# An attention stage on eight cores: who splits the values, and when GpSimd adds the biases

## The chip, the cores and the metric

The kernel runs on the 8 cores of one Trainium2 chip. Each core computes 256 of the 2048 tokens from its own copy of the inputs and doesn't wait for the other cores. The metric is the device time of the slowest core, in microseconds (us), as the median over runs. An engine of a core runs its own list of instructions in order and is held only by the semaphore waits written into that list. PE is TensorE, DVE is VectorE, ACT is ScalarE, POOL is GpSimd and SP is SyncE, which here only issues transfers.

## The reference, cut to what matters

One layer of a diffusion backbone: a neighbourhood attention beside a long convolution, then a gated convolutional feed-forward part. The change lies in the attention:

```
def one_row(args):                       # one grid row of 64 queries
    r, q_r, qp_r = args
    kb, vb = the 8 rows of keys and values around r
    s_nb = einsum('bqhd,bkhd->bhqk', q_r, kb) * scale + bias      # relative positions
    s_nb = where(band_mask, s_nb, -inf)
    s_cx = einsum('bqhd,bchd->bhqc', qp_r, k_ctx) * scale         # 256 context keys
    probs = softmax(concatenate([s_nb, s_cx]))
    return probs[:n_nb] @ vb + probs[n_nb:] @ v_ctx
```

Everything is float32. The kernel gets that accuracy from a reduced type (fp32r) by splitting: a tensor x becomes x_hi, its rounded copy, and x_lo = x - x_hi. A product is three matmuls, hi*hi, hi*lo and lo*hi (`triple`, L1611).

## The kernel before, in words

The program is a row of phases, each with its own lists of instructions for the engines: filter, hyena input, hyena, local (projections, rotary), attention, merge, up, down. A phase starts when the one before it has ended on all engines of the core. The attention phase is `attention_phase`, L1558. It works on 8 heads times 2 tiles of 128 queries, 16 units (`UNITS`), and, ahead of them, on the two halo queries next to the core's own tokens, for all heads at once (16 rows).

**The splits.** ACT rounds the context keys kx, the queries q, the rotated queries q_rot, then four blocks of keys (128x832 each), and after them the values (128x4096 and 64x512) into their hi copies (L1773, L1775). DVE makes the low parts of kx, q, q_rot (`split_low`, L1826), then eight small copies that gather the halo queries (L1837), then the low parts of the four key blocks (L1826 again). These count up the semaphore `split_l`, to 7 in all. The low parts of the values are made by POOL (L1651), in two instructions that count up `v_split`.

**The biases.** POOL starts with memsets, waits for five constants, and adds the mask to the halo bias (L1646). Then it adds a mask to the bias of each unit (L1653), two buffers in turn. Before the sum of unit 2 it makes the two value splits. SP loads the bias of unit u+2 after DVE has made the logits of unit u (L1628).

**The order around them.** PE first computes the halo scores, one key block after the other, each behind its `split_l` (L1699). DVE then adds the halo bias and takes the maximum (L1874 to L1884). PE computes the scores of unit 0 only after that, since they use the same PSUM banks. The product of the halo with the values (L1717) needs `v_split`. From there the units run as a pipeline over PE, DVE and ACT.

The two lines of POOL that the change speaks of:

```
nc.gpsimd.tensor_tensor(v_lo[at, t, :], v_raw[at, t, :], v_hi[at, t, :].bitcast(F32), ALU.subtract).then_inc(v_split, 1)
nc.gpsimd.tensor_tensor(bias[:, u % 2, CTX:], bias[:, u % 2, CTX:], mask[:, u % TILES, :], ALU.add).then_inc(masked, 1)
```

In the trace v_lo and k_lo are both parts of the tile `kv_lo`, and v_raw and k_raw are parts of `kv`. The names in the trace carry the phase as a prefix (`att_k_hi`).

Of the kernel before, what the change touches and what calls it, by code (L numbers as in the profile page):

```python
# [15 lines left out]
F32 = mybir.dt.float32  # L16
F32R = mybir.dt.float32r
ALU = mybir.AluOpType
# [1539 lines left out]
def attention_phase(nc, core):  # L1558
# [7 lines left out]
    with ExitStack() as ctx:  # L1566
        sb, ps, sem, sems = scope(nc, ctx, "att")
        k_raw, k_lo = (t[:, 0:KH * WIN].rearrange("p (c t) -> p c t", t=WIN) for t in (core.raw["kv"], core.low["kv"]))
        v_raw, v_lo = (t[:, KH * WIN:].rearrange("p (t c) -> p t c", c=D_ATTN) for t in (core.raw["kv"], core.low["kv"]))
# [3 lines left out]
        v_hi = sb("v_hi", [P, KEY_TILES, D_ATTN], F32R)  # L1573
# [17 lines left out]
        zeroed, split_h, split_l, halo_q, halo_bias, masked = (sem(n) for n in ("zeroed", "split_h", "split_l", "halo_q", "halo_bias", "masked"))  # L1591
        scores, logits, neg_max, exp_done, inverse, normed = (sem(n) for n in ("scores", "logits", "neg_max", "exp_done", "inverse", "normed"))
        flip_a, flip_b, hi_a, hi_b, lo_a, lo_b = (sem(n) for n in ("flip_a", "flip_b", "hi_a", "hi_b", "lo_a", "lo_b"))
        pv, o_out, split_v, v_split = sem("pv"), sem("o_out"), sem("split_v"), sem("v_split")
# [7 lines left out]
        parts = [(core.raw["kx"], kx_hi, kx_lo, whole), (core.raw["q"], q_hi, q_lo, whole), (core.raw["q_rot"], qr_hi, qr_lo, whole)] + [  # L1602
            (k_raw, k_hi, k_lo, c) for c in range(KH)]
        K_SPLIT = len(parts) - KH

        value_parts = ((whole, slice(0, KEY_TILES - 1)), (slice(0, GRID_W), KEY_TILES - 1))

        def rows(h):
            return slice(HEAD_DIM * (h % 2), HEAD_DIM * (h % 2) + HEAD_DIM), h // 2
# [10 lines left out]
        @block.sync  # L1620
        def _(sp):
            for dst, src in ((bias_h[:, CTX:], "rpb_halo"), (mask_h[:, :], "mask_halo"), (mask[:, :, :], "mask"),
                             (own_head[:, :], "own_head"), (pick_side[:, :], "pick_side")):
                sp.dma_start(dst, d[src]).then_inc(const_in, 16)
            for u in range(UNITS):
                if u >= 2:
                    sp.wait_ge(logits, u - 1)
                sp.dma_start(bias[:, u % 2, CTX:], d["rpb"][u // TILES, u % TILES]).then_inc(bias_in[u % 2], 16)  # L1628
            for c in range(EARLY):
                sp.dma_start(core.early[:, c, :, :], d["w_merge"][c]).then_inc(early_in, 16)  # L1630
            sp.wait_ge(early_in, 16 * EARLY)

        @block.gpsimd
        def _(pool):
            pool.memset(bias[:, :, 0:CTX], 0.0)
            pool.memset(bias_h[:, 0:CTX], 0.0)
            pool.memset(qh_hi[:, :, :].bitcast(F32), 0.0)
            pool.memset(qh_lo[:, :, :].bitcast(F32), 0.0)
            pool.memset(e[:, :, EXT:], 0.0)

            for pt in (pt_hi, pt_lo):
                pool.memset(pt[:, :, 7, 0:P].bitcast(F32), 0.0)
                last = pool.memset(pt[:, :, 2, P:2 * P].bitcast(F32), 0.0)
            last.then_inc(zeroed, 1)
            pool.wait_ge(const_in, 16 * 5)
            nc.gpsimd.tensor_tensor(bias_h[:, CTX:], bias_h[:, CTX:], mask_h[:, :], ALU.add).then_inc(halo_bias, 1)  # L1646
            for u in range(UNITS):
                if u == 2:
                    for at, t in value_parts:
                        pool.wait_ge(split_v, 1)  # L1650
                        nc.gpsimd.tensor_tensor(v_lo[at, t, :], v_raw[at, t, :], v_hi[at, t, :].bitcast(F32), ALU.subtract).then_inc(v_split, 1)  # L1651
                pool.wait_ge(bias_in[u % 2], 16 * (u // 2) + 16)
                nc.gpsimd.tensor_tensor(bias[:, u % 2, CTX:], bias[:, u % 2, CTX:], mask[:, u % TILES, :], ALU.add).then_inc(masked, 1)  # L1653

# [167 lines left out]
        def _(dve):  # L1822
            def split_low(n):
                raw, hi, lo, c = parts[n]
                dve.wait_ge(split_h, n + 1)
                nc.vector.tensor_tensor(lo[:, c, :], raw[:, c, :], hi[:, c, :].bitcast(F32), ALU.subtract).then_inc(split_l, 1)  # L1826
# [6 lines left out]
            for odd in range(2):  # L1833
                at = rows(odd)[0]
# [3 lines left out]
            last.then_inc(halo_q, 1)  # L1838
            for n in range(K_SPLIT, len(parts)):
                split_low(n)  # L1840

            def softmax_logits(out, src, table, st, done, negated, n):

                nc.vector.tensor_tensor_reduce(out=out, in0=src, in1=table, scale=1.0, scalar=MASKED, op0=ALU.add, op1=ALU.max,
                                               accum_out=st[:, 0:1]).then_inc(done, 1)
                dve.wait_ge(done, n)
                return nc.vector.tensor_scalar(st[:, 1:2], st[:, 0:1], -1.0, None, ALU.mult).then_inc(negated, 1)
# [28 lines left out]
            for g in range(2):  # L1876
                at = ds(CTX + HALF_WIN * g, HALF_WIN)
# [683 lines left out]
```

## Time and profile before

| | |
|---|---|
| median of 3 runs | 1083.15 us (1082.39 to 1085.16) |
| profiled execution, device time | 1081.4 us |
| its span on the slowest core (core 3) | 1079.6 us |
| spans of the other cores | 1064.8 to 1077.1 us |
| busy on core 3: PE, DVE, POOL, ACT | 84%, 69%, 44%, 38% |

A row of a timeline gives the start in us from the start of the span, the duration in us, the engine, the line, the operation, output <- inputs, shapes and a count; behind it, in brackets, the idle time of the engine before it and what ended it. Consecutive instructions of one form are merged into a row with their count; the duration is then from the start of the first to the end of the last. The page of the profile is that of core 3. A matmul's row has its duration to the modelled end; the distance between the starts of two matmuls in a row is what one costs in a queue.

### The profile page before, as it was taken

How to read it: one execution, taken by the hardware profiler on the slowest of the kernel's cores; microseconds unless marked ns; L12 is line 12 of the kernel's file. 1: busy time of each engine (PE TensorE's matmuls, PEld its weight loads, DVE VectorE, ACT ScalarE, POOL GpSimd, SP SyncE). 2: the span in 40 equal slices, each digit the busy share in tenths (PEclk: the TensorE clock that was granted, in tenths of full speed). 3: DMA queues.
4: the chain of work that ended last, by engine and by line, in shares of the span. 5: the costliest groups of instructions: out<-in, count | busy, mean ns of one | idle time of the engine just before them, and what ended most of it. 6: DMA issues, size and time to landing. Idle time of an engine off the chain costs nothing. (4 is left out here: it accounts for less than half of the span.)

```text
span 1079.6 us, 13227 instructions; the slowest of 8 cores (1064.8 to 1079.6 us)
## 1 busy us (share of the span) xinstructions
PE 902.0 (84%) x5014; PEld 725.2 (67%) x5014; DVE 741.5 (69%) x1004; ACT 411.5 (38%) x677; POOL 471.6 (44%) x243
## 2 busy tenths in 40 slices
PE   5697489999995799997798983899678499997995
PEld 1131268878882566575797982388578399997995
DVE  5768696786845789994877877377582569877003
ACT  0469353332311332210533104155534366665332
POOL 0059581303000158782134005223355469886782
PEclk9899689999996899999898996689898799999998
DMA  6938620200006223222847871023253146665461
GB/s 181 294 132 227 214 78 1 78 1 1 1 1 173 97 79 116 79 78 59 292 130 205 247 233 50 22 67 105 98 156 102 56 148 185 179 188 161 147 186 39
DMA packets 54664, 131.87 MB, mean 122 GB/s; under 512 B 6269, under 2 KB 12037, under 8 KB 54535
## 3 DMA queue, kind: packets, MB, share of 16 engines
q1 hardware_dynamic: 49591, 119.22, 36.4%
q10 hardware_dynamic: 5010, 11.81, 3.5%
q8 instruction: 40, 0.66, 0.2%
q14 instruction: 23, 0.19, 0.1%
HBM read 122.48 MB, written 5.77 MB: 119 GB/s over the span
## 5 line engine op out<-in xcount | busy, mean ns | idle before, releaser
L1208 POOL TENSOR_TENSOR ring_w_lo<-ring_w_raw,ring_w_hi 128x1024 fp32r<-128x1024 f32 x80 | 194.4, 2438 | 78.9 <-ACT ring_w_hi L1203 78.3
L1203 ACT ACTIVATE ring_w_hi<-ring_w_raw 128x1024 fp32r<-128x1024 f32 x80 | 84.3, 1057 | 75.5 <-DMA ring_w_raw<-in_w_down 37.1
L134 PE MATMUL hyin_acc<-hyin_act_hi,hyin_w_hi 128*128 128x512 f32 x256 | 103.3, 403 | 7.3 <-DVE hyin_act_lo L758 6.3
L134 PE MATMUL up_acc<-ffn_hi,ring_w_hi 128*128 128x258 f32 x352 | 100.9, 287 | 6.4 <-DVE ffn_lo L2188 5.6
L135 PE MATMUL hyin_acc<-hyin_act_lo,hyin_w_hi 128*128 128x512 f32 x256 | 100.9, 394 | 0.0
L136 PE MATMUL hyin_acc<-hyin_act_hi,hyin_w_lo 128*128 128x512 f32 x256 | 100.9, 394 | 0.0
L136 PE MATMUL up_acc<-ffn_hi,ring_w_lo 128*128 128x258 f32 x352 | 100.1, 284 | 0.0
L135 PE MATMUL up_acc<-ffn_lo,ring_w_hi 128*128 128x258 f32 x352 | 100.1, 284 | 0.0
L979 PE MATMUL hy_own<-hy_x_own,hy_w_own 128*128 128x260 f32 x320 | 75.7, 392 | 5.8 <-DMA hy_w_own<-in_w_in 5.7
L979 PEld LDWEIGHTS hy_own<-hy_x_own,hy_w_own 128*128 128x128 f32 x320 | 62.2, 195 | 23.3 <-DMA hy_w_own<-in_w_in 7.5
L134 PEld LDWEIGHTS up_acc<-ffn_hi,ring_w_hi 128*128 128x128 f32 x352 | 67.4, 192 | 7.2 <-issue 6.0
L297 POOL TENSOR_TENSOR filt_ksum<-filt_ksum,filt_kabs 128x512 f32<-128x512 f32 x32 | 43.8, 1368 | 64.0 <-ACT filt_kabs L438 62.0
L135 PEld LDWEIGHTS up_acc<-ffn_lo,ring_w_hi 128*128 128x128 f32 x352 | 67.7, 192 | 0.0
L136 PEld LDWEIGHTS up_acc<-ffn_hi,ring_w_lo 128*128 128x128 f32 x352 | 67.2, 191 | 0.0
L134 PEld LDWEIGHTS hyin_acc<-hyin_act_hi,hyin_w_hi 128*128 128x128 f32 x256 | 48.8, 191 | 22.6 <-DVE hyin_act_lo L758 9.0
L638 POOL TENSOR_TENSOR hyin_xsum<-hyin_xsum,hyin_sq 128x512 f32<-128x512 f32 x21 | 27.1, 1292 | 82.1 <-ACT hyin_sq L711 80.6
L1208 POOL TENSOR_TENSOR loc_w_lo<-loc_w_raw,loc_w_hi 128x1024 fp32r<-128x1024 f32 x12 | 29.4, 2454 | 65.9 <-ACT loc_w_hi L1203 65.9
L1511 DVE SCALAR_TENSOR_TENSOR loc_wm_and_sum<-loc_wm_and_sum,cond 128x512 f32<-128x512 f32 x56 | 49.6, 885 | 12.2 <-DMA loc_wm_and_sum<-in_w_mod 7.7
L134 PE MATMUL down_acc<-hid_hi,ring_w_hi 128*128 128x256 f32 x176 | 50.9, 289 | 6.1 <-PEq L122 6.1
L135 PEld LDWEIGHTS hyin_acc<-hyin_act_lo,hyin_w_hi 128*128 128x128 f32 x256 | 48.8, 191 | 10.5 <-issue 0.7
L136 PEld LDWEIGHTS hyin_acc<-hyin_act_hi,hyin_w_lo 128*128 128x128 f32 x256 | 48.8, 190 | 10.4
L1121 DVE TENSOR_TENSOR hy_prod<-hy_spec_u,hy_spec_k 128x1024 f32<-128x1024 f32 x28 | 53.4, 1963 | 0.8
(393 smaller groups left out, 2558.2 us busy)
## 6 DMA issues: line engine op xcount, KB each, us to landing
ring_w_raw<-in_w_up SPq DMA_DIRECT2D x44, 512.0 KB, 3.6
loc_wm_and_sum<-in_w_mod SPq DMA_DIRECT2D x64, 256.0 KB, 3.9
ring_w_raw<-in_w_down SPq DMA_DIRECT2D x22, 512.0 KB, 3.6
hy_w_own<-in_w_in SPq DMA_DIRECT2D x20, 512.0 KB, 3.7
filt_wm<-in_w_mod SPq DMA_DIRECT2D x8, 1024.0 KB, 13.1
ring_w_raw<-in_w_merge SPq DMA_DIRECT2D x14, 512.0 KB, 3.6
hy_kc<-scratch_kc SPq DMA_DIRECT2D x9, 512.0 KB, 6.1
att_bias<-in_rpb SPq DMA_DIRECT2D x16, 288.0 KB, 2.8
```

The lines of the kernel that those rows point to most:

```text
L134: nc.tensor.matmul(out, w_hi, x_hi, start=first, stop=False)
L135: nc.tensor.matmul(out, w_hi, x_lo, start=False, stop=False)
L136: return nc.tensor.matmul(out, w_lo, x_hi, start=False, stop=last)
L297: nc.gpsimd.tensor_tensor(ksum[:, :], ksum[:, :], kabs[:, n % KABS, :], ALU.add).then_inc(ksum_done, 1)
L638: nc.gpsimd.tensor_tensor(xsum[:, :], xsum[:, :], sq[:, k % 2, :], ALU.add).then_inc(x_used, 1)
L979: last = nc.tensor.matmul(own[:, j % QB, 0:NQ], w_own[:, j % WQ, k, :], x_own[:, k, :], start=(k == 0), stop=(k == KD - 1))
L1121: tt(prod[:, i % 2, n, :], flat(us[:, a, :]), flat(ks[:, b, :]), ALU.mult).then_inc(prods, 1)
L1203: self.nc.scalar.activation(self.hi[:, slot, :, :], self.raw[:, slot, :, :] if there is None else there, ACT.Copy).then_inc(self.hi_done, 1)
L1208: self.nc.gpsimd.tensor_tensor(self.lo[:, slot, :, :], self.raw[:, slot, :, :] if there is None else there, self.hi[:, slot, :, :].bitcast ...
L1511: nc.vector.scalar_tensor_tensor(out, wm[:, n % WM, :], core.cond[:, kk, 0:1], out, ALU.mult, ALU.add).then_inc(mod_step, 1)
```

## The change

POOL gets a wait: it doesn't add the halo bias, nor any other, until all seven low parts of kx, q, q_rot and the keys are made. The two value splits leave POOL's list. DVE gets them, with the same operands, behind the four key blocks and ahead of the halo logits, each behind the wait for ACT's rounded values.

```
--- before.py
+++ after.py
@@ -1643,12 +1643,9 @@
                 last = pool.memset(pt[:, :, 2, P:2 * P].bitcast(F32), 0.0)
             last.then_inc(zeroed, 1)
             pool.wait_ge(const_in, 16 * 5)
+            pool.wait_ge(split_l, len(parts))
             nc.gpsimd.tensor_tensor(bias_h[:, CTX:], bias_h[:, CTX:], mask_h[:, :], ALU.add).then_inc(halo_bias, 1)
             for u in range(UNITS):
-                if u == 2:
-                    for at, t in value_parts:
-                        pool.wait_ge(split_v, 1)
-                        nc.gpsimd.tensor_tensor(v_lo[at, t, :], v_raw[at, t, :], v_hi[at, t, :].bitcast(F32), ALU.subtract).then_inc(v_split, 1)
                 pool.wait_ge(bias_in[u % 2], 16 * (u // 2) + 16)
                 nc.gpsimd.tensor_tensor(bias[:, u % 2, CTX:], bias[:, u % 2, CTX:], mask[:, u % TILES, :], ALU.add).then_inc(masked, 1)
@@ -1838,6 +1835,9 @@
             last.then_inc(halo_q, 1)
             for n in range(K_SPLIT, len(parts)):
                 split_low(n)
+            for at, t in value_parts:
+                dve.wait_ge(split_v, 1)
+                nc.vector.tensor_tensor(v_lo[at, t, :], v_raw[at, t, :], v_hi[at, t, :].bitcast(F32), ALU.subtract).then_inc(v_split, 1)
```

## Rows read from the trace of the kernel before

**Rows 1.** Spans and granted TensorE clock of the cores.
```profile
core 0: 1077.1 us, clock 0.921
core 3: 1079.6 us, clock 0.918
core 4: 1076.3 us, clock 0.920
```

**Rows 2.** Stretches of core 3: busy time (and count) by engine, PEclk, DMA share, GB/s.
```profile
667.00:676.40 9.40, 2.84 (x9) 1.10 (x9) 9.40 (x2) 0.18 (x1) 9.40 (x2) 0.50 0.00 0
676.40:683.60 7.20, 7.03 (x27) 3.32 (x27) 2.94 (x2) 0.00 (x0) 1.12 (x1) 0.63 0.00 0
...
688.70:701.00 12.30, 11.32 (x37) 4.16 (x38) 1.50 (x7) 1.59 (x7) 2.82 (x2) 0.59 0.15 46
701.00:771.00 70.00, 62.06 (x438) 55.60 (x438) 48.15 (x107) 33.75 (x73) 17.07 (x12) 0.93 0.22 67
```

**Rows 3.** Waits on core 3 from 650 to 692 us: total, times, longest.
```profile
PE att_s_ps L1612 <- DVE kv_lo L1826: 19.0, 2, 12.4
...
DVE att_e_h L1874 <- PE att_s_ps L1614: 4.3, 1, 4.3
```

**Rows 4.** Timeline of DVE on core 3, from the query splits to the halo logits.
```profile
659.12 1.23 DVE L1826 TENSOR_TENSOR q_rot_lo<-q_rot,att_qr_hi 128x1040 fp32r<-128x1040 f32 x1
...
661.02 4.66 DVE L1837 CAST att_qh_hi<-att_qr_hi 64x8 fp32r<-64x8 f32 x1
...
665.79 1.03 DVE L1826 TENSOR_TENSOR kv_lo<-kv,att_k_hi 128x832 fp32r<-128x832 f32 x1
...
683.64 0.41 DVE L1874 CUSTOM_DVE_ANT_0 att_e_h<-att_s_ps,att_bias_h 16x256 f32<-16x256 f32 x1 [4.29 <-PE att_s_ps L1614]
```

**Rows 5.** Key splits of cores 3 and 0: ns min/median/max, first and last start.
```profile
L1826 DVE TENSOR_TENSOR kv_lo<-kv,att_k_hi x4: 1012/1559/9658, 665.8 to 678.3; 128x832 fp32r<-128x832 f32 x4
...
L1826 DVE TENSOR_TENSOR kv_lo<-kv,att_k_hi x4: 1010/2576/12232, 661.3 to 678.5; 128x832 fp32r<-128x832 f32 x4
```

**Rows 6.** Timeline of POOL on core 3, the same stretch.
```profile
660.93 1.99 POOL L1646 TENSOR_TENSOR att_bias_h<-att_bias_h,att_mask_h 16x832 f32<-16x832 f32 x1 [2.83 <-DMA att_pick_side<-in_pick_side]
662.88 2.76 POOL L1653 TENSOR_TENSOR att_bias<-att_bias,att_mask 128x576 f32<-128x576 f32 x2
665.96 9.55 POOL L1651 TENSOR_TENSOR kv_lo<-kv,att_v_hi 128x4096 fp32r<-128x4096 f32 x1 [0.32 <-ACT att_v_hi L1775]
```

**Rows 7.** Timeline of ACT on core 3: rounding of keys and values.
```profile
658.62 3.24 ACT L1773 ACTIVATE att_k_hi<-kv 128x832 fp32r<-128x832 f32 x4
661.76 4.12 ACT L1775 ACTIVATE att_v_hi<-kv 128x4096 fp32r<-128x4096 f32 x2
```

**Rows 8.** Timeline of DVE on cores 0 and 5: the first key split.
```profile
661.32 4.14 DVE L1826 TENSOR_TENSOR kv_lo<-kv,att_k_hi 128x832 fp32r<-128x832 f32 x1
...
655.33 5.53 DVE L1826 TENSOR_TENSOR kv_lo<-kv,att_k_hi 128x832 fp32r<-128x832 f32 x1
```

**Rows 9.** Timeline of PE on core 3: halo scores, blocks 2 to 4, then unit 0.
```profile
676.45 0.39 PE L1612 MATMUL att_s_ps<-att_kx_hi,att_qh_hi 128*16 128x256 f32 x1 [6.60 <-DVE kv_lo L1826]
...
679.14 0.41 PE L1612 MATMUL att_s_ps<-att_kx_hi,att_qh_hi 128*16 128x256 f32 x1
...
681.82 0.28 PE L1612 MATMUL att_s_ps<-att_kx_hi,att_qh_hi 128*16 128x256 f32 x1
...
685.13 0.38 PE L1612 MATMUL att_s_ps<-att_kx_hi,att_q_hi 64*128 64x256 f32 x1 [1.66 <-DVE att_stat L1878]
```

**Rows 10.** Timeline of PE on core 3: halo values, and the merge phase's first matmuls.
```profile
691.16 0.63 PE L1613 MATMUL att_o_ps<-kv_lo,att_pth_hi 128*16 128x512 f32 x1
691.59 0.63 PE L1614 MATMUL att_o_ps<-att_v_hi,att_pth_lo 128*16 128x512 f32 x1
...
775.70 0.55 PE L134 MATMUL merge_acc<-merge_in_hi,ring_w_hi 128*128 128x258 f32 x1 [6.13 <-DVE merge_in_lo L2051]
776.05 0.42 PE L135 MATMUL merge_acc<-merge_in_lo,ring_w_hi 128*128 128x258 f32 x1
```

More of the change, by code:

```diff
@@ L1645, in _ @@
             pool.wait_ge(const_in, 16 * 5)
+            pool.wait_ge(split_l, len(parts))
             nc.gpsimd.tensor_tensor(bias_h[:, CTX:], bias_h[:, CTX:], mask_h[:, :], ALU.add).then_inc(halo_bias, 1)
             for u in range(UNITS):
[L1648 to L1651, printed above, removed]
                 pool.wait_ge(bias_in[u % 2], 16 * (u // 2) + 16)
@@ L1840, in _ @@
                 split_low(n)
+            for at, t in value_parts:
+                dve.wait_ge(split_v, 1)
+                nc.vector.tensor_tensor(v_lo[at, t, :], v_raw[at, t, :], v_hi[at, t, :].bitcast(F32), ALU.subtract).then_inc(v_split, 1)
             def softmax_logits(out, src, table, st, done, negated, n):
```

## The prediction, made before the changed kernel was run

> **What bounds the kernel now.** I read the spans of the cores first: core 3 ends last, at 1079.6 us, with cores 0 and 4 behind it by 2.5 and 3.3 us [rows 1]. The chain of waits on the page follows only the last matmuls of the down phase, so it says nothing of the attention; for that I took the waits of the stretch from 650 to 692 us, and then the timelines of DVE, POOL, ACT and PE side by side. PE waits 19.0 us for DVE's low parts of the keys, in two waits, and DVE then waits 4.3 us for the last halo scores [rows 3]. No engine does anything else of use there: from 667 to 676.4 us PE has 2.84 us of work and ACT 0.18, while DVE and POOL are both busy for the whole 9.4 us with two instructions each [rows 2]. So the stage is set by the chain key splits, halo scores, halo logits, scores of unit 0; what it loses ahead of the halo logits at 683.64 us [rows 4], the whole core loses.
>
> Why the key splits are late is in two timelines laid over each other. One small cast of 64x8 takes 4.66 us [rows 4], exactly while POOL does its three bias sums, 660.93 to 665.64 [rows 6]. The first key split then takes 1.03 us, but one takes 9.66 [rows 5], about as long as POOL's large value split, 9.55 us [rows 6]. So a DVE instruction on these operands stands still while POOL is at work. On core 0 the sums hit the first key split (4.14 us instead of 1.01) and the value split another (12.2 us); on core 5 the first takes 5.53 [rows 5, 8].
>
> **The change part by part.**
>
> *POOL waits for the key splits.* Until 660.93 us POOL sits in memsets and the wait for constants [rows 6], and DVE isn't disturbed. With the sums gone from there the cast takes about 0.2 us, as its neighbours do, and the eight casts end at 661.3 instead of 665.8: this is what core 0 shows, whose first key split starts at 661.3 [rows 5]. ACT ends the four rounded key blocks by 661.86 [rows 7], ahead of DVE. Four key splits at 1.01 us [rows 5] then end at 665.3, against 679.3 before (the last start, 678.3, and 1.01 us [rows 5]). Behind POOL's new wait stand the halo bias and all 16 bias sums. Their readers are the halo logits and the logits of unit 0; nothing else of POOL's is in its queue, no transfer is issued there, and SP's bias loads wait for DVE's logits, so they move with them. The sums take 1.99 + 2.76 = 4.75 us [rows 6] and so are done at 670.1 if they come first.
>
> *PE.* The halo scores start at about 662.4. A block costs 679.14 - 676.45 = 2.69 us at the lower clock (PEclk 0.50 from 667 to 676.4 is 1.2 GHz [rows 2]), and about 1.5 at the higher [rows 9]. At worst all four run low: 662.4 + 4 x 2.69 = 673.2. With two of them low it is 670.8.
>
> *DVE gets the value splits.* They wait for ACT's rounded values, ready at 665.88 [rows 7]. A DVE split of 4096 elements isn't in the trace. The nearest rows are 1.01 us for 832 and 1.23 for 1040 elements [rows 4, 5], a slope of 1.06 ns: 1.23 + 3056 x 1.06 ns = 4.5 us, and 0.65 for the 512. The ends: no contention with POOL (665.9 + 5.15 = 671.1), and on the other side DVE no faster than POOL is at it, 9.55 us and an eighth of that, behind all three sums (670.1 + 10.7 = 680.8). I take 5.15 us and the sums first: on core 3 the cast waited through all three sums, and on core 5 5.53 less 1.01 us of its own is again nearly the 4.7 of all three [rows 4, 8]. The value splits then run from 670.1 to 675.3.
>
> *Sum.* Halo logits at 675.3 instead of 683.64: 8.3 us earlier. POOL's own value splits (10.7 us) leave no hole, since its next sums wait for transfers behind the logits. The halo values need `v_split` only some 7 us after the halo logits, so they don't wait.
>
> *What is late next.* PE now has nothing to do from about 671 to the scores of unit 0 at 676.8. Before, it came to them after 1.66 us of idling [rows 9], at the higher clock. In the merge phase PE comes out of 6.13 us of idling and its first matmuls take 0.55 and 0.42 us, where 256 columns take 0.28 at the higher clock [rows 9, 10]. So I expect the lower clock there. The nine matmuls of unit 0 have 832 columns a triple against the halo block's 1088: 832/1088 x (2.69 - 1.5) = 0.9 us lost. The scores of unit 1 lie beside DVE's work. The halo values already run mostly low: starts 0.43 us apart [rows 10], PEclk 0.59 from 688.7 to 701 [rows 2]. All 27 at 0.43 would be 11.6 us, at half of it 5.8; of the 11.32 us of PE work in that stretch [rows 2] some 10.2 are theirs (the rest is the halo's transposes). So the new price lies between +1.4 and -4.4; I take nothing, as the work just ahead of them is as thin as before. The Trainium skill has a rule that speaks against the change here: by its page "TensorE: Matmul & The Clock Gate", section "What's actually happening", the throttled state is the default and only activity releases it. Held to that rule alone, each hole that the change opens for PE has a price; the row of the merge phase agrees, and by a sum without it the gain would be 8.3.
>
> Together: -8.3 + 0.9 = -7.4 us on core 3. Later phases begin when this one ends and have no clock of their own, so they shift. The profiled execution took 1081.4 us (span 1079.6) and would take 1074.0; it is 1.75 below the median of the runs shown, which gives **1075.7 us**. Core 0 starts the phase with the same delay and would win about as much or more (two of its key splits took 4.1 and 12.2 us [rows 5, 8]), so core 3 still ends last.
>
> **The rivals.**
>
> *DVE gets in between POOL's sums.* A waiting DVE instruction was let in before POOL's third sum on core 0: 4.14 us there is two sums and its own work [rows 8]. If it gets in after the first sum: 665.3 + 1.99 + 4.5 = 671.8 for the large split, POOL's second sum to 673.2, the small split to 673.9. That is 1.4 us better, 1074.3. The rule for it is the Trainium skill's, "SBUF — State Buffer", section "Who interferes with whom": a DVE instruction with two SBUF inputs and a GpSimd one that reads SBUF exclude each other, and the second blocks until the first finishes. The rows of cores 3 and 5 agree with the exclusion and not with the end of it: those instructions waited through the sums that followed. If there were no exclusion on these operands, 671.1 and a gain of 12.5 - 0.9: 1071.5; the key splits speak against that.
>
> *The lower clock stays.* PE begins unit 0 cold, and the halo values run all low: 1.4 us, and unit 1 and the first flips another 1.5. 1078.6. For it: the wait of some 5 us that is new. Against: before, PE idled 12.4 and 6.6 us here [rows 3, 9] and came out of it in the same stage.
>
> *Slower.* The place is the loop of units, 70 us with 62.1 of PE work at a mean clock of 0.93 [rows 2]. If the cold start pushes it into a pattern where PE's short holes keep the clock low, work that took w us takes 2w. It decides at w = 7.4; at w = 12 the time is 1087.8. Against it: the loop came out of an equally cold stretch before, and reached 0.93.
>
> *The gain goes elsewhere.* If core 0 or 4 gains nothing for a reason that I don't see, the end comes only some 2.5 us earlier [rows 1], 1080.6. Against it: core 0's key splits show the same stall [rows 5].
>
> **Chances and range.** Forecast 0.56, DVE let in earlier 0.19, no exclusion 0.05, lower clock 0.12, gain lost elsewhere 0.04, slower 0.04. The likeliest case alone spans 1074 to 1077.5. The range to 8 in 10 takes in the early hand-over and most of the cold case: 1071 to 1079. No change means within 0.3%, 3.25 us, about what a measurement of this kernel can tell. Faster by more than that (below 1079.9): 0.56 + 0.19 + 0.05 + 0.11 = 0.91; within it 0.05; slower 0.04.
>
> **What will show it.** In the changed kernel's timelines: every cast near 0.2 us and four key splits of 1.0; POOL's halo bias right behind the last of them; a large value split on DVE whose duration is 4.5 us and a wait of some 4; halo logits within 0.2 us of the small split, not behind PE, and 9.4 us after the values are rounded (675.3 - 665.9; before, 17.8). Unit 0's nine scores at the lower clock. It is wrong if the halo logits wait for PE, if the key splits are still held up, or if the stretch from halo logits to the merge phase is longer than before by over 3 us.

## The result, and the profile after

The changed kernel takes 1075.11 us (median of 8 runs, 1073.43 to 1080.37) against 1082.39 before, beside it on the same chip (median of 7). The ratio is 0.994, with a 95% interval of 0.9921 to 0.996. That is 4 to 9 us faster, about 6.5; the forecast was 7.4 and 1075.7 us. A later group of runs, with its own runs of the kernel before, gave 0.9911 (0.9884 to 0.9937), 9.7 us faster. Some runs were disturbed (the cores of a die at a lower granted clock, the time longer), and all medians, ratios and mean spans here leave them out.

The profiled execution now has core 0 as its slowest core, not core 3:

```profile
core 0: 1073.5 us, clock 0.922
...
core 3: 1059.6 us, clock 0.927
...
core 6: 1072.3 us, clock 0.921
```

Core 3 fell by 20 us and core 0 by 3.6 [rows 1]. Neither is the change alone: a core reaches the attention phase earlier or later from one execution to the next. In the profile before, GpSimd's first memset of the phase came between 646.9 and 656.9 us on the eight cores, and after between 646.1 and 661.9; core 3 came 9.6 us earlier than before and core 0 2.7 later. So a single span says little, and below each core's clock starts at its own first memset.

DVE on core 0 after (timeline; the phase begins at 658.44), where [rows 4] answers for core 3:

```profile
663.74 0.17 DVE L1834 CAST att_qh_hi<-att_qr_hi 64x8 fp32r<-64x8 f32 x1
663.82 0.17 DVE L1834 CAST att_qh_lo<-q_rot_lo 64x8 fp32r<-64x8 f32 x1
664.02 3.83 DVE L1823 TENSOR_TENSOR kv_lo<-kv,att_k_hi 128x832 fp32r<-128x832 f32 x4
668.64 7.00 DVE L1840 TENSOR_TENSOR kv_lo<-kv,att_v_hi 128x4096 fp32r<-128x4096 f32 x1 [0.79 <-ACT att_v_hi L1772]
...
675.56 1.88 DVE L1840 TENSOR_TENSOR kv_lo<-kv,att_v_hi 64x512 fp32r<-64x512 f32 x1
677.37 0.41 DVE L1874 CUSTOM_DVE_ANT_0 att_e_h<-att_s_ps,att_bias_h 16x256 f32<-16x256 f32 x1
```

The cast of 4.66 us is gone, the four key splits take 3.83 us in a row, and the halo logits stand right behind the small value split, no longer behind PE. POOL on the same core, the answer to [rows 6]:

```profile
668.00 1.96 POOL L1647 TENSOR_TENSOR att_bias_h<-att_bias_h,att_mask_h 16x832 f32<-16x832 f32 x1 [7.18 <-DVE kv_lo L1823]
669.93 1.43 POOL L1650 TENSOR_TENSOR att_bias<-att_bias,att_mask 128x576 f32<-128x576 f32 x1
...
671.32 5.57 POOL L1650 TENSOR_TENSOR att_bias<-att_bias,att_mask 128x576 f32<-128x576 f32 x1
```

Laid over each other: the large value split is ready at 668.64, while POOL is in its first sum. That ends at 669.96, but the split goes on waiting through the second sum, to about 671.3. Then it runs for some 4.3 us while the third sum stands (5.57 us instead of 1.4). The small split then waits for the third sum. Here both engines work in turn, never together. So the waits written into its list are not all that holds an engine, as the description of the chip ahead had it: an instruction of DVE or POOL can also stand while one of the other works.

PE's new idle time, from the waits of core 0 (650 to 692 us; total, times, longest), against 19.0 and 1.7 us before [rows 3, 9]:

```profile
PE att_s_ps L1612 <- DVE kv_lo L1823: 7.9, 1, 7.9
...
PE att_s_ps L1612 <- DVE att_stat L1878: 5.5, 1, 5.5
```

And PE's first two matmuls of unit 0 after that hole:

```profile
678.86 0.58 PE L1612 MATMUL att_s_ps<-att_kx_hi,att_q_hi 64*128 64x256 f32 x1 [5.51 <-DVE att_stat L1878]
679.24 0.41 PE L1613 MATMUL att_s_ps<-kx_lo,att_q_hi 64*128 64x256 f32 x1
```

0.41 us for 256 columns is the lower clock; at the higher it was 0.28 [rows 9]. The stretches of core 0 (columns as in [rows 2]) say the same:

```profile
668.00:677.40 9.40, 5.35 (x28) 2.67 (x26) 8.76 (x3) 1.89 (x3) 8.89 (x3) 0.86 0.00 0
677.40:683.00 5.60, 4.14 (x18) 4.12 (x18) 3.28 (x14) 1.70 (x3) 0.00 (x0) 0.50 0.00 0
683.00:695.80 12.80, 11.75 (x39) 4.13 (x37) 2.04 (x7) 2.04 (x7) 2.81 (x2) 0.58 0.15 46
695.80:766.70 70.90, 62.13 (x438) 55.67 (x438) 46.57 (x107) 34.58 (x73) 17.08 (x12) 0.93 0.21 66
```

The scores of units 0 and 1 ran wholly at 1.2 GHz (0.50). The loop of units behind is as before, 0.93 [rows 2].

The phase in three parts, for this and all the runs below. Each number is the mean over the eight cores of one profiled execution, in us: from GpSimd's first memset to the halo logits, from there to DVE's first use of the halo values, and from there to the first rounding of the merge phase. The last column is the mean span of all cores over the runs that the ratio uses; it moves less than the slowest core does.

| kernel | to halo logits | halo values | loop of units | whole phase | ratio of times (95%) | mean span |
|---|---|---|---|---|---|---|
| before | 27.7 | 17.0 | 68.5 | 113.2 | 1 | 1072.5, 1073.5 |
| the change | 18.9 | 18.1 | 68.9 | 105.9 | 0.9940 (0.9921 to 0.9960) | 1066.0 |
| the change again | 18.9 | 17.1 | 68.8 | 104.8 | 0.9911 (0.9884 to 0.9937) | 1064.1 |
| wait alone | 15.1 | 21.3 | 67.8 | 104.2 | 0.9938 (0.9908 to 0.9968) | 1065.3 |
| move alone | 19.0 | 15.7 | 67.7 | 102.4 | 0.9902 (0.9866 to 0.9937) | 1063.5 |
| move alone again | 19.4 | 16.1 | 67.5 | 103.0 | 0.9898 (0.9863 to 0.9933) | 1063.3 |
| units behind the values | 16.3 | 18.3 | 68.9 | 103.5 | 0.9912 (0.9881 to 0.9944) | 1062.6 |
| PE kept busy | 18.9 | 15.4 | 68.2 | 102.6 | 0.9892 (0.9851 to 0.9933) | 1062.3 |
| both of these | 16.3 | 15.7 | 68.4 | 100.4 | 0.9874 (0.9850 to 0.9898) | 1059.9 |
| both, and the flips | 16.3 | 14.4 | 68.4 | 99.1 | 0.9901 (0.9872 to 0.9929) | 1059.9 |

The wait alone, the move alone, the units behind the values and PE kept busy ran on one chip and share its runs of the kernel before (mean span 1072.5); the other four, the change again among them, share those of another (1073.5). The first row of the change had its own, of which no spans are on record.

The halo-values column mixes two lengths, and this matters for what follows. Of the 27 matmuls of a core's halo values, either some 6 to 9 or some 17 to 21 run at the lower clock (0.43 us from start to start) and the others at the higher (0.23), in all kernels but the last. With the change this part therefore takes 16.0 to 16.3 us or 18.3 to 18.9: two cores and six in the first execution, five and three in the second, and that is why the same kernel has means of 18.1 and 17.1. Before, it was 15.3 to 15.6 us on two cores and 17.2 to 18.0 on six. The loop of units takes between 67.2 and 70.9 us on a core, before as after. What decides the length for a core isn't shown, so differences of 1 us in these two columns, and in the whole phase, tell nothing by themselves, and cores are best compared within a group.

### The profile page after: what moved, and what is told of

Same layout as the page of the kernel before. It is cut to its first block and busy times, and to the rows that moved or that the text cites. A ratio compares the mean times of both kernels' runs of the same rounds, so it can differ in the third digit from the quotient of the medians.

```text
span 1073.5 us, 13228 instructions; the slowest of 8 cores (1059.6 to 1073.5 us)
## 1 busy us (share of the span) xinstructions
PE 907.5 (85%) x5014; PEld 729.0 (68%) x5014; DVE 732.8 (68%) x1006; ACT 411.1 (38%) x677; POOL 465.1 (43%) x241
## 5 line engine op out<-in xcount | busy, mean ns | idle before, releaser
L134 PEld LDWEIGHTS up_acc<-ffn_hi,ring_w_hi 128*128 128x128 f32 x352 | 67.5, 192 | 7.1 <-issue 6.0
L135 PEld LDWEIGHTS up_acc<-ffn_lo,ring_w_hi 128*128 128x128 f32 x352 | 67.7, 192 | 0.0
L136 PEld LDWEIGHTS up_acc<-ffn_hi,ring_w_lo 128*128 128x128 f32 x352 | 67.2, 191 | 0.0
L1511 DVE SCALAR_TENSOR_TENSOR loc_wm_and_sum<-loc_wm_and_sum,cond 128x512 f32<-128x512 f32 x56 | 46.8, 836 | 13.6 <-DMA loc_wm_and_sum<-in_w_mod 9.4
```

The source lines that it names most:

```text
L134: nc.tensor.matmul(out, w_hi, x_hi, start=first, stop=False)
L135: nc.tensor.matmul(out, w_hi, x_lo, start=False, stop=False)
L136: return nc.tensor.matmul(out, w_lo, x_hi, start=False, stop=last)
L1511: nc.vector.scalar_tensor_tensor(out, wm[:, n % WM, :], core.cond[:, kk, 0:1], out, ALU.mult, ALU.add).then_inc(mod_step, 1)
```

## The experiments

**The wait alone.** GpSimd's sums wait for the key splits, but GpSimd keeps the value splits (edit against the kernel before):

```
+            pool.wait_ge(split_l, len(parts))
             nc.gpsimd.tensor_tensor(bias_h[:, CTX:], bias_h[:, CTX:], mask_h[:, :], ALU.add).then_inc(halo_bias, 1)
...
                 if u == 2:
                     for at, t in value_parts:      # stays on GpSimd
```

> Only the wait: GpSimd's sums stand behind the seven key splits, and GpSimd still makes the value splits, ahead of the sum of unit 2. From GpSimd's first memset to the halo logits it was 27.7 us before (mean of the cores) and 19.0 with the whole change; to the end of the halo values about 44.5 and 37. Theory A: what cost the time was GpSimd's value split of 9.55 us in the way of the key splits, and whichever part takes it out of there gives nearly all of the gain. Then the halo logits come at 15.0, behind PE alone, the normalising of the halo waits for GpSimd's value split until about 24, and the halo values end at 36.5 to 38.5: 6 to 8 us faster than before, about the time of the whole change. Theory B: the two parts add up, the wait being worth the three sums (4.75 us) and the move the rest: halo values at about 40, 4 to 5 us faster than before.

Ratio 0.9938: as fast as the whole change, within the intervals. Theory A's numbers came out: halo logits at 15.1 us, the end of the halo values at 36.4 (15.1 + 21.3), against 44.6 before. The value split didn't vanish, it moved under work that could bear it. On core 6 (DVE, then POOL):

```profile
673.31 0.41 DVE L1875 CUSTOM_DVE_ANT_0 att_e_h<-att_s_ps,att_bias_h 16x256 f32<-16x256 f32 x1 [4.96 <-PE att_s_ps L1614]
...
678.00 5.88 DVE L1893 TENSOR_SCALAR att_e_h<-att_e_h,att_stat 16x1088 f32<-16x1088 f32 x1
```
```profile
673.22 10.07 POOL L1652 TENSOR_TENSOR kv_lo<-kv,att_v_hi 128x4096 fp32r<-128x4096 f32 x2
```

The halo logits read PSUM on one side and run beside POOL's split undisturbed. The normalising of the halo has its data in SBUF; it takes 5.88 us instead of the 0.8 that it takes elsewhere, until POOL is through (5.0 to 5.9 us on the eight cores). The steps on one column between them are in SBUF too and are not held up (0.14 us for the reciprocal at 677.82), so the place of the operands is not the whole difference.

**The move alone.** DVE splits the values, and GpSimd adds its biases as early as before (edit against the changed kernel):

```
-            pool.wait_ge(split_l, len(parts))
             nc.gpsimd.tensor_tensor(bias_h[:, CTX:], bias_h[:, CTX:], mask_h[:, :], ALU.add).then_inc(halo_bias, 1)
```

> Only the move: VectorE makes the value splits behind the keys, GpSimd doesn't wait and adds its three biases as early as before, in the middle of the casts and key splits. Theory A: the sums hold VectorE up to 10 us after the first memset, four key splits end at 14, the value splits at 19.2, and PE, at the lower clock for the first two blocks, ends its halo scores at 19 to 21: halo logits at 19.5 to 21, 6 to 8 us faster than before, at most 2 us behind the whole change. Theory B: the move alone is worth what the wait isn't, 3.5 to 4.5 us: halo logits at 23 to 24.

Ratio 0.9902 (0.9866 to 0.9937), about 10.6 us: theory A again, with halo logits at 19.0 us (18.6 to 20.0 on the cores, where 19.5 to 21 was expected) and more than the 6 to 8 us expected. Core 0, DVE:

```profile
653.81 8.20 DVE L1822 TENSOR_TENSOR kv_lo<-kv,att_k_hi 128x832 fp32r<-128x832 f32 x4
661.94 5.01 DVE L1839 TENSOR_TENSOR kv_lo<-kv,att_v_hi 128x4096 fp32r<-128x4096 f32 x2
666.88 0.41 DVE L1873 CUSTOM_DVE_ANT_0 att_e_h<-att_s_ps,att_bias_h 16x256 f32<-16x256 f32 x1
```

The key splits are held up by the three sums (8.20 us against 3.83), but the value splits then run when POOL has nothing to do: 5.01 us for both, where the sum of the forecast had 5.15 and the change takes 8.8. The halo logits come at the same time. The difference is on PE, whose hole ahead of unit 0 is shorter. Its first matmul there, on cores 0 and 6:

```profile
668.36 0.38 PE L1612 MATMUL att_s_ps<-att_kx_hi,att_q_hi 64*128 64x256 f32 x1 [2.67 <-DVE att_stat L1877]
...
676.84 0.50 PE L1612 MATMUL att_s_ps<-att_kx_hi,att_q_hi 64*128 64x256 f32 x1 [4.07 <-DVE att_stat L1877]
```

0.38 us is the higher clock, as before [rows 9]. Seven of the eight cores have 0.38 here, behind holes of 1.66 to 2.79 us; core 6, with 4.07, has 0.50 and goes on at the lower. With the whole change all eight have 0.58, behind holes of 5.00 to 6.38. In the second run of the move (below) one core has 0.58 behind a hole of 2.75 us, so near there the length of the hole alone doesn't decide. Cores of one group differ by less than the means: the halo values take 15.1 to 15.2 us on the six cores where they are short and unit 0 kept the clock, against 16.0 to 16.3 on such cores with the change.

**The move alone, again**, beside the change on one chip:

> The move without the wait, again, beside the whole change on one chip. If the wait costs more on PE's clock than it gives on VectorE, this is 2 to 4 us faster than the whole change (1070.5 to 1073), with a phase of 102 to 104 us against 105.9; if the first result was chance, the two agree within 1.5 us.

Ratio 0.9898 against 0.9911: the two intervals cover each other, so the end-to-end time doesn't tell them apart; the medians, 1070.9 and 1072.4 us, differ by the 1.5 that was to separate the two readings. The phase is shorter by 1.8 us here and by 3.5 in the first pair, the mean span by 0.8. The wait brings nothing that these runs can show. What it costs by the rows is unit 0 at the lower clock, about 1 us on cores of one group, less the at most 0.5 us by which its halo logits come earlier; that it costs more, or anything end to end, is not shown.

**The change again:**

> The whole change, unaltered, on the same chip as the others of this group, so that they can be set against it: 6 to 8 us faster than before (1074 to 1076), phase up to merge 105 to 107 us (mean of the cores).

1072.4 us against 1082.3, 9.7 us at the ratio of 0.9911: more than expected, with a phase of 104.8 just below the range.

**GpSimd's sums of the units behind the value splits.** On top of the change:

```
+            pool.wait_ge(v_split, len(value_parts))
             for u in range(UNITS):
                 pool.wait_ge(bias_in[u % 2], 16 * (u // 2) + 16)
```

> The whole change, and GpSimd's sums of the units (not that of the halo) wait for the value splits too. If the 18.9 us to the halo logits are set by GpSimd and VectorE taking turns, the large value split waits only for the halo bias: halo logits at 16.4 instead of 19.0, with durations of 5.2 to 5.8 us for the large value split (7.0 now) and 0.6 for the small one (1.9 now). The time falls by 2.0 to 3.5 us against the whole change, about 8.5 to 11 against before, the upper end if PE then meets unit 0 at the higher clock. If the value split itself is the 7.0 us, nothing moves.

Halo logits at 16.3 to 16.4 on every core, as worked out. Core 6:

```profile
670.14 5.60 DVE L1841 TENSOR_TENSOR kv_lo<-kv,att_v_hi 128x4096 fp32r<-128x4096 f32 x1 [0.79 <-ACT att_v_hi L1773]
...
675.66 0.68 DVE L1841 TENSOR_TENSOR kv_lo<-kv,att_v_hi 64x512 fp32r<-64x512 f32 x1
```
```profile
669.50 1.95 POOL L1647 TENSOR_TENSOR att_bias_h<-att_bias_h,att_mask_h 16x832 f32<-16x832 f32 x1 [7.18 <-DVE kv_lo L1824]
676.42 2.77 POOL L1651 TENSOR_TENSOR att_bias<-att_bias,att_mask 128x576 f32<-128x576 f32 x2 [4.96 <-DVE kv_lo L1841]
```

The large split now waits for one sum alone and is let in when that ends (671.45): 1.3 us of waiting and 4.3 of work. With the next sums waiting behind the split instead of standing in POOL's queue, no sum passes it. The phase is 1.3 to 2.4 us shorter than the change's. Not all of the 2.6 us arrives, since PE soon falls to the lower clock: five cores begin unit 0 at the higher clock, behind holes of 2.52 to 2.80 us, and three at the lower (3.55 to 3.62), but by unit 1 all eight are at the lower, and on all eight the halo values are of the long kind (17.9 to 19.0 us). The time as a whole is not told apart from the change (0.9912).

**PE kept busy in the hole.** On top of the change:

```
             halo_scores()
+            for _ in range(24):
+                nc.tensor.matmul(t_ps[0:HQ, 1, 0:HALF_WIN], qh_hi[:, 1, 0:HQ], k_hi[:, 0, 0:HALF_WIN], start=True, stop=True)
```

> The whole change, and PE does 24 more matmuls (16 rows of the halo queries by 416 keys, into a bank that is overwritten before it is read; their results are not used) between the halo scores and unit 0, some 4.6 us in the hole of 5.5. If the price of the change on PE is the lower clock after that hole, the nine scores of unit 0 take 1.3 instead of 2.3 us, and the stretch from the halo logits to the merge phase falls from 87.0 (mean of the cores) to 85.5 to 86: 1.0 to 1.5 us faster than the whole change. If the clock also holds through the halo values, up to 4 us more. If it isn't the hole that sets the clock, the scores stay at 0.21 us from start to start and the time stays.

Core 0, the last of them and the beginning of unit 0:

```profile
674.18 1.11 PE L1732 MATMUL att_t_ps<-att_k_hi,att_qh_hi 128*16 128x416 f32 x5
676.02 0.38 PE L1612 MATMUL att_s_ps<-att_kx_hi,att_q_hi 64*128 64x256 f32 x1 [0.73 <-DVE att_stat L1880]
676.24 0.28 PE L1613 MATMUL att_s_ps<-kx_lo,att_q_hi 64*128 64x256 f32 x1
676.36 0.28 PE L1614 MATMUL att_s_ps<-att_kx_hi,q_lo 64*128 64x256 f32 x1
```

The scores start 0.12 us apart instead of 0.21, on all eight cores: it is the hole that sets their clock. Nothing else was changed, and the stretch from the halo logits to the merge phase falls to 83.6 us, against 87.0 and 85.9 with the change in two executions. That is 2.3 to 3.4 us, more than the 1.0 to 1.5 expected. Within a group it is what was expected: the halo values take 14.6 to 14.9 us where they took 16.0 to 16.3, and 17.2 where they took 18.3 to 18.9. The rest is that six cores have short halo values here, two and five with the change, and a loop shorter by 0.6 us on the mean; that the idle matmuls do this too is not shown.

**Both cures**, with 12 of the idle matmuls, as the hole is shorter:

> The sums of the units behind the value splits, and 12 idle matmuls (results not used) on PE between the halo scores and unit 0, some 2.3 us of a hole of 2.6 to 3. If the two costs found so far are separate (2.6 us of taking turns between GpSimd and VectorE; the lower clock after PE's hole), they add up: halo logits at 16.4 us after GpSimd's first memset, scores of unit 1 at the higher clock too, and the whole phase up to merge 98.5 to 101 us, against 105.9 with the change, 103.5 and 102.6 with either cure alone. Time 1066 to 1070, 5 to 8 us faster than the change. If the earlier halo logits only bring PE into another cold stretch, the phase stays at 102 to 104.

As far as one execution can tell, they add up: the scores of units 0 and 1 start 0.12 us apart on all eight cores. The phase is 100.4 us, 4.4 to 5.5 less than the change's, and the time 1068.9, ratio 0.9874 (0.9850 to 0.9898). Against the change on the same chip, 1072.4, the medians differ by 3.5 us, less than expected; the mean spans differ by 4.2 (1059.9 and 1064.1), and those of single runs don't overlap (1059.0 to 1062.0, and 1062.7 to 1065.5). So on the mean of the cores it beats the change. On the slowest core this is likely and not settled, since the ratios' intervals still touch (0.9898 and 0.9884); that it beats the kernel before by 11 to 16 us is settled.

**Both, and idle matmuls around the halo's transposes**, five ahead of and five behind them:

> As the one before, and five more idle matmuls each ahead of and behind the halo's transposes, where PE otherwise has about 1 and 1.5 us of nothing and, in all traces so far, comes out at the lower clock into the halo values. If the thin stretch there sets their clock, their 27 matmuls start 0.23 us apart instead of 0.43 and the stretch from the halo logits to the end of the halo values falls from 15 to 18 us to about 13: 2 to 4 us faster than the one before. If the flips wait behind the idle matmuls at the lower clock, it loses up to 2 us.

On core 2 the halo values now start 0.23 us apart from their first matmul on:

```profile
669.88 1.11 PE L1742 MATMUL att_t_ps<-att_k_hi,att_qh_hi 128*16 128x416 f32 x5
670.89 0.40 PE L1612 MATMUL att_o_ps<-att_v_hi,att_pth_hi 128*16 128x512 f32 x1
671.13 0.39 PE L1613 MATMUL att_o_ps<-kv_lo,att_pth_hi 128*16 128x512 f32 x1
```

Cores 3, 5 and 6 do the same; on cores 0 and 1 they start 0.26 apart. In all the kernels without these matmuls a single core began its halo values like that (core 7 with PE kept busy). So the thin stretch ahead of them sets the clock that they begin with. On cores 4 and 7 the added matmuls and the transposes themselves ran at the lower clock (1.91 us for five, 1.11 on core 2), and the first three halo values still start 0.43 apart: there the stretch is 16.2 us, against 13.4 on core 2, the loss that the expectation allowed for. On the mean it falls by 1.3 us, to 14.4. But the mean span stays at 1059.9 us and the ratio at 0.9901 is no better; why the 1.3 us don't come through isn't shown, and the mean spans of single runs scatter by more (1058.2 to 1061.7). Core 2 itself has a loop of units of 70.4 us, with the lower clock in it (transposes of 1.11 us for four, where 0.66 is the usual), but such loops are nothing new, 70.9 us on core 3 before and on core 0 with the change, and the mean of the loop is 68.4 us as in the run without these matmuls:

```profile
679.74 0.66 PE L1677 MATMUL att_t_ps<-ident,att_e 128*128 128x128 f32 x4
...
682.93 1.11 PE L1677 MATMUL att_t_ps<-ident,att_e 128*128 128x128 f32 x4
```

## Why the prediction was right, point by point

- *The key splits.* Forecast: casts of 0.2 us, four splits of 1.01 us, POOL's halo bias right behind. Measured: 0.17, 3.83 for all four (1.02 to 1.03 each), and POOL's first sum 0.15 us after the last. Right.
- *The cause.* The forecast put the delay on POOL being at work on SBUF operands. The wait alone and the move alone each bring nearly the whole gain (0.9938 and 0.9902), so the sum of the two parts is not the sum of two gains. What had to go was the 9.55 us split in the way of the keys, and either part takes it away. The forecast priced the change as a whole and didn't ask what each part was worth; its own working had the sums leave the keys only to stand in the way of the values, so that the wait swaps one collision for another.
- *The value splits on DVE.* 4.5 and 0.65 us were forecast, 5.15 together; by the rows of the move alone it is 5.01 for both. The slope from the key splits held over five times the length.
- *Who gets in when.* Forecast: behind all three sums, halo logits at 675.3 (19.6 us after POOL's first memset, which on that core came at 655.7), and as a rival in between, 673.9 or 18.2. Measured: behind the second sum, and 18.9 on all eight cores. Neither was quite right. The forecast's number still came close because the order mattered little: the small split waited for the third sum, so all three sums and both splits stood ahead of the halo logits one after the other, 9.4 us in all (668.00 to 677.44) where the forecast had 10.0. The halo logits were 8.7 us earlier instead of 8.3, on the mean of the cores (27.7 to 18.9). The rule of the Trainium skill that was weighed ("SBUF — State Buffer", section "Who interferes with whom") says that the second one blocks until the first finishes. The exclusion held for every split and sum. That the waiting one gets in at the end of the first was so where nothing else stood ready in POOL's queue (1.3 us of waiting, with the units behind the values), and not in the change, where the next sum stood ready.
- *PE's clock.* Forecast: the hole brings the lower clock for unit 0 and costs 0.9 us; halo values unchanged. Measured on core 0: from PE's start on unit 0 to DVE's logits 2.48 us (678.86 to 681.34), against 1.45 on core 3 before (685.13 to 686.58): 1.0 more. Unit 1 ran at the lower clock too and cost nothing more, as forecast: its logits came 6.05 us after the halo logits (683.42 less 677.37), against 4.96 before (688.60 less 683.64). From the halo logits to the merge phase it was 1.5 us more in one execution and 0.4 in the other (85.5 to 87.0 and 85.9), which differ by the number of cores with long halo values; within a group the halo values took about 0.7 us more where they are short and 1.2 where they are long. The step was right, and the run with PE kept busy shows its cause.
- *The sum.* -8.7 + 1.5 = -7.3 us in the phase of the first profile (113.2 to 105.9, rounding apart), -8.4 in the second; forecast -7.4. That the first agrees to 0.1 us is luck: its two terms were off by 0.4 and 0.6 us in opposite directions. The time, 6.5 us (4 to 9) and 9.7 us (7 to 13), holds it.
- *Which core ends last.* Here the prediction failed. It reasoned that core 3 keeps the end, from the one profile. Core 0 ended last, and in other runs another. The end is the latest of eight cores whose arrival at this phase shifts by 10 us and more between executions, so no single execution shows a gain that all cores share; the runs together do. The rival that a second core would gain nothing and hold the end (1080.6) was wrong because every core gained: the halo logits came after 26.7 to 28.8 us on the eight cores before and after 18.9 on all of them now.

## What to carry to other kernels

When one engine's instruction has a duration many times that of its like, lay the timeline of the engine that shares its operands' memory over it before judging either; and then ask what moving the one long instruction gives by itself, since removing one collision can make another: here the move alone did as much as the move with the wait. An earlier result leaves idle time behind it on TensorE: price the clock after the hole together with the gain. With eight cores that arrive at different times, measure a stage on every core from its own start; the slowest core's span buries 3 us. And look at the single cores before comparing means: where they fall into groups, a mean also counts the cores in each.

## What the runs showed of the hardware that was not expected

A VectorE instruction that waits for GpSimd is mostly not let in at the end of the instruction that held it if GpSimd has the next one ready. It waited through two sums in the change (7.00 us for 4.3 of work), through three for a cast of 64x8 (4.65 us on core 4 of the move alone, 4.66 before), and through one where nothing stood behind it (5.60). There is an exception: on core 2 of the move alone a cast that waited 1.86 us got in between two sums that followed each other at once. What decides it isn't shown. When the waiting one was let in, GpSimd's next instruction stood in turn, 5.57 us instead of 1.4.

A softmax step with an operand in PSUM runs beside a GpSimd instruction without delay (0.41 us), while one with its operand in SBUF, a plain scaling of 16 rows, waited 5 us for it. Steps on a single column (0.14 us) didn't wait, though their operands are in SBUF as well.
